# A two-layer backbone kernel: the wait for the dense expert part moved behind the last step, and ScalarE's order in the scan changed

### What does this kernel compute?

```python
SEQ, CTX_LEN, D_MODEL = 512, 256, 1024
def ssd_scan(x, dt, a_coef, bm, cm, init):          # for 8 groups of 4 heads, chunks of 128
    xd, a, a_cs, bmc = ssd_prep(x, dt, a_coef, bm)
    cmc = cm.reshape(bmc.shape)
    st_in, st_fin = ssd_states(xd, a_cs, bmc, init)
    lmat = jnp.exp(segsum(a))
    cb = jnp.einsum('bclgn,bcsgn->bcgls', cmc, bmc)
    y_diag = jnp.einsum('bcgls,bgrcls,bcsgrp->bclgrp', cb, lmat, xd)
    y_off = jnp.einsum('bclgn,bcgrpn,bgrcl->bclgrp', cmc, st_in, jnp.exp(a_cs))
    return (y_diag + y_off).reshape(x.shape), st_fin

def peer_block(xb):                                  # 8 heads, 128 keys, 16384 experts, top 16
    q = (xb @ q_w).reshape(-1, 8, 2, 128)
    s = jnp.einsum('thkc,hknc->thkn', q, keys)
    s1, i1 = lax.top_k(s[:, :, 0], 16); s2, i2 = lax.top_k(s[:, :, 1], 16)
    cand = (s1[..., :, None] + s2[..., None, :]).reshape(nt, 8, 256)
    cidx = (i1[..., :, None] * 128 + i2[..., None, :]).reshape(nt, 8, 256)
    top, pos = lax.top_k(cand, 16)
    idx = jnp.take_along_axis(cidx, pos, axis=-1)
    g = jax.nn.softmax(top, axis=-1)
    a = jax.nn.gelu(jnp.einsum('td,thkd->thk', xb, u[idx]))
    return jnp.einsum('thk,thkd->td', g * a, v[idx])

for i in range(2):                                   # m: adaLN shift, scale, gate, six rows
    h = modulate(x, norm_w[i, 0], m[0], m[1])
    x = x + m[2] * (ssd_mixer(h, hc, ...) if i == 0 else pool_mixer(h, ...))
    x = x + m[5] * peer(modulate(x, norm_w[i, 1], m[3], m[4]), ...)
return rmsnorm(x, final_norm_w)
```

### What was edited?

In the expert layer VectorE feeds 24 steps where it fed 30 ahead of `gate_part(1)`, and feeds all 288 before it waits for the last dense block; the tiles 0 and 1 are added (and in layer 1 normed and stored) ahead of tiles 2 and 3. ScalarE's GELU calls move to match. In the scan, ScalarE widens the decay rows of chunk q+1 inside `exps` of chunk q instead of ahead of its own chunk, and `tokens` transposes the four latent tiles before the two context tiles, with the SiLUs of the context tiles between ScalarE's copies.

```diff
--- before.py
+++ after.py
@@ -72,8 +72,8 @@
 V_SLOTS = FIRST_V + list(range(X_SLOT, SLOTS)) + list(range(SPARE, X_SLOT))
 V_BLOCKS = V_SLOTS[:HALF] + [s + HALF - SPARE for s in V_SLOTS[HALF:]]
 SCORE_PAIRS = (24, 28)
-EARLY_GELUS, LATE_GELUS = {10: 1, 24: 2, 31: 3}, {47: 6, 52: 7, 56: 8, 59: 9}
-GATE_GELUS = ({14: 4, 29: 5}, {3: 10, 15: 11, 28: 12})
+EARLY_GELUS, LATE_GELUS = {10: 1, 24: 2, 31: 3}, {47: 6, 52: 7, 56: 8, 61: 9}
+GATE_GELUS = ({14: 4, 29: 5}, {8: 10, 21: 11})
 PGROUPS = 4
 EPS = 1e-6
 LOWEST = -3.0e38
@@ -93,6 +93,7 @@
 ST_BANKS = (5, 6, 7, 2, 5)
 TURN_BANKS = (3, 3, 2, 4)
 F_TILES, B_TILES = (0, 1, 2, 3, 4), (1, 0, 5, 4, 3)
+TOKEN_ORDER = (2, 3, 4, 5, 0, 1)
 SERIES = 9
 
 
@@ -473,7 +474,7 @@
                 if layer == 0:
                     bias_rows(1, 0, 5, in_nextb)
                 else:
-                    for t in (0, 2, 3):
+                    for t in range(LAT - 1):
                         store(t)
                 meet(sp, n, [])
 
@@ -481,7 +482,7 @@
             if layers == 2:
                 bias_rows(1, 5, 6, in_nextb)
                 peer_loads(1)
-            store(1)
+            store(LAT - 1)
             sp.wait_ge(x_out, 16 * layers)
             sp.wait_ge(stored, n.own(stored))
 
@@ -682,6 +683,8 @@
                 s_.activation(e_mat, psum[:, 3, :].rearrange("p (h l) -> p h l", h=HPG), ACT.Exp).then_inc(
                     e_ready, n.post(e_ready))
                 act.wait_ge(dee_ps, 2 * q + 2)
+                if q + 1 < LAT * GROUPS:
+                    widen(*divmod(q + 1, LAT))
                 if c == 0:
                     act.wait_ge(st_done, g + 1)
                 if c > 1:
@@ -729,18 +732,19 @@
             evacuate_conv(0, 5)
             evacuate_conv(0, 6)
             load_xbc(1)
-            for k in range(3, 6):
-                silu(0, k)
+            widen(0, 0)
 
             for g in range(GROUPS):
                 more = g < GROUPS - 1
-                for t in range(TT):
-                    act.wait_ge(tok_ps, TT * g + t + 1)
-                    s_.copy(tok[:, t, :], psum[:, 3 + t % 2, 0:3 * P]).then_inc(tok_ready, n.post(tok_ready))
+                for i, t in enumerate(TOKEN_ORDER):
+                    if i == LAT:
+                        for k in range(3, 6):
+                            silu(g, k)
+                    act.wait_ge(tok_ps, TT * g + i + 1)
+                    s_.copy(tok[:, t, :], psum[:, 3 + i % 2, 0:3 * P]).then_inc(tok_ready, n.post(tok_ready))
                 silu(g, CONVS - 1)
                 if g > 0:
                     normed(g - 1)
-                widen(g, 0)
                 for j in range(ZS):
                     evacuate(z_number(g, j), z_t[:, j, :], ACT.Silu)
                 if more:
@@ -755,14 +759,12 @@
                     silu(g + 1, 0)
                 else:
                     gate_diagonals(2, 4)
-                widen(g, 1)
                 exps(g, 1)
                 if more:
                     evacuate_conv(g + 1, 2)
                     silu(g + 1, 1)
                 else:
                     gate_diagonals(4, 6)
-                widen(g, 2)
                 exps(g, 2)
                 if more:
                     evacuate_conv(g + 1, 3)
@@ -770,14 +772,11 @@
                     silu(g + 1, 2)
                 else:
                     gate_diagonals(6, 8)
-                widen(g, 3)
                 exps(g, 3)
                 if more:
                     evacuate_conv(g + 1, 5)
                     evacuate_conv(g + 1, 6)
                     load_xbc(g + 2)
-                    for k in range(3, 6):
-                        silu(g + 1, k)
             normed(GROUPS - 1)
             act.wait_ge(ysq_ps, n.take(ysq_ps))
             s_.activation(rms[:, 0:LAT], psum[:, 0, 0:LAT], ACT.Sqrt, bias=eps[:, 0:1],
@@ -885,9 +884,9 @@
                     one_hots(1, i)
                     if i in GATE_GELUS[1]:
                         gelus(GATE_GELUS[1][i])
-                for g in range(13, GROUPS_16):
+                for g in range(12, GROUPS_16):
                     gelus(g)
-                for t in (0, 2, 3, 1):
+                for t in range(LAT):
                     norms([(x_res[:, t, :], dump)], res_ready, t)
                 meet(act, n, [rms_ready, oh_act, w_ev])
 
@@ -999,15 +998,17 @@
 
             def tokens(g):
 
-                pe.wait_ge(xs_ready, CONVS * g + 6)
+                pe.wait_ge(xs_ready, CONVS * g + 3)
                 pe.wait_ge(e_ready, 2 * LAT * g)
-                for t in range(TT):
-                    if t >= 2:
-                        pe.wait_ge(tok_ready, TT * g + t - 1)
+                for i, t in enumerate(TOKEN_ORDER):
+                    if i == LAT:
+                        pe.wait_ge(xs_ready, CONVS * g + 6)
+                    if i >= 2:
+                        pe.wait_ge(tok_ready, TT * g + i - 1)
                     for j in range(3):
                         src = cv_c[:, j, t * P:(t + 1) * P] if t < CTX else \
                             cv[g % 2][:, j, (t - CTX) * P:(t - CTX + 1) * P]
-                        ins = nc.tensor.transpose(psum[:, 3 + t % 2, j * P:(j + 1) * P], src, ident[:, :])
+                        ins = nc.tensor.transpose(psum[:, 3 + i % 2, j * P:(j + 1) * P], src, ident[:, :])
                     ins.then_inc(tok_ps, n.post(tok_ps))
 
             def states(g, lo, hi):
@@ -1807,20 +1808,23 @@
                         feed(2)
                 feed(8)
                 soft_out(*CHUNK_ORDER[7])
-                feed(30)
+                feed(24)
                 gate_part(1)
                 feed(60)
                 dve.wait_ge(x_in, (layer + 1) * 16)
                 add_to(0, h_row[:, 0, :])
+                feed(STEPS + LAG - done[0])
+                add_to(1, h_row[:, 1, :])
+                if layer == 1:
+                    final(0)
+                    final(1)
                 dve.wait_ge(vb_done, (layer + 1) * NKEY)
                 for t in range(DT):
                     gated_rows(lambda h: psum[:, 4 + 2 * t + h, :], v_blk[:, t, :])
                     add_to(GT + t, v_blk[:, t, :])
-                feed(STEPS + LAG - done[0])
-                add_to(1, h_row[:, 1, :])
                 if layer == 1:
-                    for t in (0, 2, 3, 1):
-                        final(t)
+                    final(2)
+                    final(3)
                 meet(dve, n, [dve_step])
 
             peer(0)
```

### What did one profiled run look like?

How to read it: one execution, slowest core, us unless ns; L and a number is a source line. 1 busy time by engine, 2 the same in 40 slices (tenths; PEclk the granted TensorE clock), 3 DMA queues, 4 the chain that set the end, 5 groups by cost and what they waited for, 6 DMA issues and landing times. The chain is left out here.

```text
span 3520.8 us, 36865 instructions
## 1 busy us (share of the span) xinstructions
PE 3189.6 (91%) x12568; PEld 2132.4 (61%) x12568; DVE 2691.7 (76%) x5061; ACT 954.7 (27%) x2074; POOL 1403.4 (40%) x1341
## 2 busy tenths in 40 slices
PE   7999999979899989999798895899989999799895
PEld 2555555544788878666464332688878766565342
DVE  2788888760799979996997645499989997799663
ACT  3233333330221147100462002221127400164000
POOL 1232232220123355447656631022355446656661
PEclk9999999989999989999899997999999999899997
DMA  5222223231558899999999993457899999999994
GB/s 214 78 96 102 96 96 108 90 132 72 209 200 312 300 374 329 350 373 408 378 360 382 409 366 129 164 195 271 306 365 324 324 384 385 408 349 360 409 405 168
DMA packets 246715, 948.74 MB, mean 269 GB/s; under 512 B 28288, under 2 KB 28416, under 8 KB 241280
## 3 DMA queue, kind: packets, MB, share of 16 engines
q0 software_dynamic: 147456, 536.94, 40.7%
q1 hardware_dynamic: 97056, 387.43, 29.7%
q10 hardware_dynamic: 2016, 22.02, 1.7%
HBM read 939.99 MB, written 6.29 MB: 269 GB/s over the span
## 5 line engine op out<-in xcount | busy, mean ns | idle before, releaser
L550 POOL DMA_INDIRECT mod_row<-in_u,ids x512 | 621.1, 1213 | 1186.0 <-DVE dots L1723 798.9
L1210 PE MATMUL psum<-v_blk,w_blk 128*128 128x512 f32 x2048 | 928.3, 604 | 49.1 <-DMA v_blk<-in_v 42.9
L917 PE MATMUL psum<-h_d,u_blk 128*128 128x256 f32 x4096 | 937.0, 388 | 24.5 <-DMA u_blk<-in_ut 18.8
L917 PEld LDWEIGHTS psum<-h_d,u_blk 128*128 128x128 f32 x4096 | 791.1, 195 | 170.4 <-issue 35.9
L1312 DVE SCALAR_TENSOR_TENSOR y_acc<-v_ring,wts,y_acc 128x1024 f32<-128x1024 f32 x508 | 653.7, 1287 | 141.1 <-DMA v_ring<-in_v,ids 133.7
L558 POOL DMA_INDIRECT v_ring<-in_v,ids x512 | 574.8, 1123 | 359.2 <-DVE y_acc L1312 211.5
L1723 DVE CUSTOM_DVE_ANT_0 mod_row<-mod_row,h_row 128x1024 f32<-128x1024 f32 x512 | 624.5, 1223 | 113.9 <-DMA mod_row<-in_u,ids 109.2
L1210 PEld LDWEIGHTS psum<-v_blk,w_blk 128*128 128x128 f32 x2048 | 385.2, 193 | 503.7 <-issue 405.4
L917 PE MATMUL psum<-h_t,w_blk 128*128 128x512 f32 (+3 forms) x1184 | 437.1, 526 | 5.2 <-ACT h_t L634 5.2
L838 ACT ACTIVATE o<-iota,tab_t 128x128 f32<-128x128 f32 x1024 | 313.0, 388 | 232.1 <-PE psum L1227 232.0
L917 PEld LDWEIGHTS psum<-h_t,w_blk 128*128 128x128 f32 (+1 forms) x1184 | 222.0, 190 | 192.9 <-issue 181.8
(11 more groups left out here) (228 smaller groups left out, 2962.3 us busy)
## 6 DMA issues: line engine op xcount, KB each, us to landing
u_blk<-in_ut SPq DMA_DIRECT2D x256, 512.0 KB, 6.5
v_blk<-in_v SPq DMA_DIRECT2D x256, 512.0 KB, 6.8
w_blk<-in_mod_wt SPq DMA_DIRECT2D x80, 512.0 KB, 3.3
w_blk<-in_q_w SPq DMA_DIRECT2D x12, 2048.0 KB, 8.7
w_blk<-in_xbc_w ACTq DMA_DIRECT2D x7, 2048.0 KB, 7.8
w_blk<-in_mod_w SPq DMA_DIRECT2D x4, 2048.0 KB, 18.0
w_blk<-in_out_w SPq DMA_DIRECT2D x4, 2048.0 KB, 7.9
mod_row<-in_u,ids POOLq DMA_INDIRECT x512, 7.8
```

The costliest lines, as they stand in the source:

```text
L550: pool.indirect_dma_start(u_buf[k % RING], None, a["u"], bass.IndirectOffsetOnAxis(ids[:, i:i + 1], 0)).then_inc(u_full[k % RING], 16)
L917: ins = mm(dst, lhs(j), rhs(j), start=(j == 0), stop=(j == k - 1))
L1210: ins = mm(psum[:, 4 + 2 * t + h, :], w_blk[:, V_SLOTS[i], t * P:(t + 1) * P], v_blk[:, k % DRING, h * 512:(h + 1) * 512], start=(i == 0), ...
```

### How fast was the old version?

| | |
|---|---|
| measured, median of 3 | 3523.4 us (3521.69 to 3524.64) |
| profiled execution, own time / span | 3522.53 / 3520.8 us |
| busy PE, DVE, ACT, POOL | 91%, 76%, 27%, 40% of the span |
| 400 to 500 us (scan) | PE busy 92.63, DVE 81.72, ACT 37.13 of 100 us |
| 3300 to 3400 us (experts) | DMA share 1.03, 409 GB/s |
| ACT in the scan: table load, three context SiLUs | 1.28 us, 1.03 us |
| VectorE behind the wait in layer 1: two dense tiles | 3477.24 to 3482.4 us |
| last VectorE instruction, end of the span | 3513.1, 3520.8 us |

### What did the forecast say?

TensorE was taken to bound the scan, about 92% busy; at layer ends the path was dense blocks, VectorE's work behind them, then the store. Gains of 20 + 24 + 27 + 24 = 95 us gave 3429 us, range 3400 to 3462.

### Did it help?

The edit saved 2.3% of the run time.

The changed kernel took 3439.71 us (median of 4, 3437.78 to 3441.87) against 3522.55 us (median of 4, 3518.28 to 3524.64): 82.8 us less, ratio 0.9767 with a 95% interval of 0.975 to 0.9783. Its profiled span is 3439.6 us where it was 3520.8.

A forecast was written before the change was run, and what follows sets the result against it.

The forecast's parts named there:

- Layer 0's end: End of layer 0: value steps done while VectorE idles 55.9 us for the last dense block, 24 us gained.
- Layer 1's end: End of layer 1: value steps done while VectorE idles 43.1 us for the last dense block, about 27 us gained.
- done inside the idle time: Layer ends: 14 value steps fit VectorE's idle wait, leaving two dense tiles (5.1 us), one norm and one store behind TensorE.
- The earlier gate part: Expert layers: second gate part starts 6 steps sooner, about 12 us net gained per layer despite 27 us of gather DMA.
- Removes most: Second gate part: starting it 6 steps sooner removes most of the 22.3 us that TensorE stands before it.
- The widening: Scan: TensorE's 28.7 us of waits, in 21 gaps, for widened decay rows should go when issued one chunk ahead.
- The token order: Scan: latent tiles first, yet TensorE meets the SiLU wait midway; context tiles end about 1 us later, costing about 8 us.
- The scan as a whole: Scan: 28.7 us from the widening minus about 8 for the token order, or 20 us gained.
- The other side of the forecast: Rival: gathers delay dense blocks by 27 us in both layers, split transposes cost 2.3 us in 8 groups; 3538 us; slower 0.02.

### Why was the prediction nearly right, and which terms were off?

The prediction was 3429 us with 3400 to 3462 as its range; measured were 3439.7 us. Of the 95 us forecast, 82.8 came. (95 off 3523.4 us is 3428.4, not 3429, which changes nothing.) Part of the closeness is luck: the scan's sum came out by two errors that cancelled.

**The main cause** is the wait for the last dense block, moved behind VectorE's last expert step. Before, VectorE idled 55.9 and 43.1 us in it with 14 steps undone and did them after TensorE had finished. With this part alone in the kernel the time fell from 3516.8 to 3471.1 us, 45.7 us less where the whole change brought 82.8, and the stretches behind TensorE's last block fell from 33.5 to 8.5 us in layer 0 and from 43.6 to 15.7 us in layer 1. Nearly as much came from widening the decay rows one chunk ahead, 39.8 us alone.

**Layer 0's end, forecast 24 us:** right. The stretch shrank by 24.7 us in the changed kernel.

**Layer 1's end, forecast 27 us:** the largest miss. The step that failed was that the steps would be "done inside the idle time". Alone, the moved wait gave 27.9 us. Together with the earlier gate part it gave 17.9, because VectorE came to be the later of the two: TensorE's last block ended at 3413.9 us, VectorE's last step at 3418.3, and with the second tile's row and the norms of the first two tiles VectorE took up the dense result only at 3423.93, 10.1 us late. The chain that ended last in the changed kernel runs there through the gathers:

```profile
3396.74 9.07 DMA v_ring<-in_v,ids
3405.81 0.02 issue
3405.83 1.30 DVE y_acc L1313
...
3411.59 5.42 DMA v_ring<-in_v,ids
3417.02 0.02 issue
3417.04 1.30 DVE y_acc L1313
3418.34 0.02 issue
3418.36 1.30 DVE h_row L1310 x2
```

The idle time was spent twice in the sum: by the 14 steps, and by the earlier gate part, which ends TensorE sooner. Alone that part cut VectorE's wait in layer 1 from 43.1 to 21.0 us. Fourteen value steps took 22.4 us in the kernel before (3482.4 to 3504.8 us). They fit into 43.1 us, and with the row and norms behind them not into 21.0.

The two engines' ends, counted from layer 1's first transposes, show how the order turned. With the moved wait alone VectorE's last step ended at 1206.3 us and TensorE's last block at 1223.0. In the changed kernel they ended at 1223.2 and 1218.8. So the earlier gate part brought TensorE's end only 4.2 us forward, less than the 7 us by which that stretch spreads, and VectorE came 16.9 us later. From its first transposes to the end, layer 1 took 1274.8 us before, 1238.7 with the moved wait alone, 1257.4 with the earlier gate part alone and 1244.5 with both: there the earlier gate part brought nothing that can be seen on top of the moved wait. In layer 0 the two did add up: to the next rows' first product it was 1279.0 us before, 1256.7, 1267.6 and 1245.8 with both. Why VectorE came so late in layer 1 is only in part known. Its waits for gathered rows grew by 6.6 us there (123.9 to 130.5) and those for the gates' products by 7.0 (16.6 to 23.6), but the latter vary as much between kernels that leave this layer alone (16.4 to 22.7).

**The earlier gate part, forecast 12 us a layer net:** about right as a size where it stood alone (21.5 us for 24), and in layer 0 with the moved wait, but not in layer 1 with it. Alone it brought the last dense block 11.2 us (layer 0) and 17.4 us (layer 1) sooner, in the whole change 8.5 and 12.4; these stretches spread by 7 to 12 us between kernels that do not touch them. "Removes most" of TensorE's stand was too much: about half went, 22.3 to 10.6 us in layer 1.

**The widening, forecast 28.7 us:** too small. Alone it gave 39.8 us, and by the scan's end 35.6 us against the kernel before and 38.1 against the mean of the three kernels with the old scan (the kernel before and the two runs that changed only the expert layers: 774.3, 779.2 and 776.7 us). The listed waits leave out what a stop costs around itself: from start to start, products behind a 1.51 us wait came 1.67 us later than without it, and a whole group at full clock took 78.43 us for 83.34, 4.9 us less for 4.1 us of listed waits. The clock did the rest: it fell behind the wait for the context SiLUs in two to five of the eight groups of the old scan and in none with the widening alone.

**The token order, forecast to cost 8 us:** the direction was right, and so was the direct cost of about 1 us a group, but a term was missing. Alone the order cost 21.0 us. At full clock a group took 1.05 us longer in it, 8.4 us in eight groups. TensorE reaches the context tiles while ScalarE still has a table load and three SiLUs to do, so its wait grew from 12.8 to 21.8 us, and behind that longer wait the granted clock fell, with this part alone in all eight groups and in the changed kernel in six of eight. The step that failed is that the prediction had no term for the clock. With the order alone 20.8 us of clock were missing in the scan, against 7.9 to 13.2 in three kernels with the old scan, and of the 15.9 to 18.3 us by which the scan grew 8 to 10 are left for it. In the changed kernel:

```profile
363.00:364.00 1.00, 0.00 (x0) 0.00 (x0) 0.95 (x2) 0.98 (x3) 0.00 (x0) 1.00 0.96 397
364.00:365.00 1.00, 0.00 (x0) 0.00 (x0) 0.98 (x2) 0.99 (x2) 0.00 (x0) 0.80 0.93 332
365.00:366.00 1.00, 0.13 (x1) 0.13 (x2) 0.97 (x4) 0.82 (x3) 0.00 (x0) 0.50 1.00 410
366.00:367.00 1.00, 1.00 (x6) 1.00 (x7) 0.93 (x3) 0.19 (x1) 0.00 (x0) 0.50 0.88 377
...
370.00:371.00 1.00, 1.00 (x2) 0.44 (x2) 0.76 (x2) 0.77 (x2) 1.00 (x1) 0.50 0.79 233
371.00:372.00 1.00, 1.00 (x3) 0.31 (x2) 0.00 (x0) 0.00 (x0) 1.00 (x3) 0.79 0.79 307
372.00:373.00 1.00, 1.00 (x4) 0.45 (x3) 0.60 (x1) 0.00 (x0) 1.00 (x3) 1.00 0.92 274
```

From 365 to 371 us TensorE has the lower clock, while it works fully from 366 on. The Trainium skill, in TensorE: Matmul & The Clock Gate, section What's actually happening, says that TensorE's clock has only two states and that the lower, 1.2 GHz, is where idling leads; the trace agrees, with 1.00 ahead of the stop and 0.50 behind it.

**The scan as a whole, forecast 20 us:** 18.5 measured (20.9 against the mean of the three kernels with the old scan), but by luck: the widening was forecast 7 to 9 us too small and the token order 8 to 10 us too cheap, and the two errors cancelled.

**The other side of the forecast**, that the gathers would delay every dense block by their full time and cancel the gain in both layers, did not happen: with the moved wait alone the stretches up to the last dense block were 1248.2 and 1223.0 us, against 1245.5 and 1231.2. That rival's own terms, 3523.4 us and eight times 2.3 us, give 3541.8 us and not 3538. Gathers and dense blocks did meet, in a milder form: with the earlier gate part in as well, VectorE's last steps, which wait for gathered rows, came behind TensorE's end in layer 1.

The four parts alone add up to 45.7 + 39.8 + 21.5 - 21.0 = 86.0 us against 82.8 together. The intervals of the four are too wide to read the 10 us of layer 1 from this sum; the timelines show them.

### What carries over to other kernels?

Work that one engine still has behind a wait for another belongs ahead of that wait, and the gain is the part of the tail that it empties; but two changes that draw on the same idle time share it, so set the later of the two engines' new ends against each other before adding the terms. A new wait of TensorE is priced by the wait and by the clock that may fall behind it, and a listed wait is not the full price of a stop: here removing 4.1 us of them a group gave 4.9 us at full clock. When two kernels' clocks are compared, the clock missing in an unchanged scan (7.9 to 13.2 us here) is the measure of what counts as a difference. Change parts that touch one stretch one at a time: here the token order hid a loss of about 20 us inside a gain of 83, and the whole change without it would likely have been faster still (the scan took 738.6 us with the widening alone and 755.8 with the token order too), but it was not run.

### What did the runs show of the hardware?

- The same stop of 2.9 us did not always cost the clock. In the changed kernel, one group after the windows that show its clock at 0.50 from 365 to 371 us, a stop of 2.91 us (up to 448.07 us) left it at full:

```profile
445.00:450.00 5.00, 2.09 (x11) 1.29 (x10) 4.83 (x9) 4.33 (x9) 0.41 (x1) 1.00 0.88 356
450.00:455.00 5.00, 5.00 (x13) 2.28 (x12) 3.37 (x5) 2.44 (x4) 5.00 (x6) 1.00 0.42 120
```

  That group took 79.5 us, the one with the fall 82.2 (the latent transposes start at 360.92, 443.12 and 522.60 us). Shorter stops cost it too: behind the 1.55 us stop of the old scan the clock fell to 0.50 in two, five and three of eight groups in three kernels whose scan is the same. With the widening alone the same stop never cost it. What decides this the runs do not show.
- ScalarE's switch to SiLU behind the copies cost 1.28 us:

```profile
362.62 0.86 ACT L744 COPY tok<-psum 128x384 f32<-128x384 f32 x2 [0.25 <-PE psum L1011]
363.50 1.28 ACT L663 ACT_TABLE_LOAD   x1
364.79 1.03 ACT L663 ACTIVATE cv_c<-cv_c 128x256 f32<-128x256 f32 x3
```

  The Trainium skill, in ScalarE: Activation LUTs, section What ACT_TABLE_LOAD costs, puts a switch at about 2.66 us, of which 1283 ns are the load and the rest a drain. The load agrees; no such drain shows here, since the first SiLU starts 0.01 us behind the load and the load 0.02 us behind the copies, and the measurement decides.
